# Order of the expert tiles within layer one's passes

## What was changed

Three things change in the list of places; no other line does. In passes 5, 8, 13 and 15 the expert with one tile stands before the expert with three tiles, and so its weights are also loaded first. Passes 10 and 11 held `r(0)` with four tiles, and `r(7)` and `r(8)` with two each; now pass 10 is `r(7)` and the first half of `r(0)`, and pass 11 the second half of `r(0)` and `r(8)`. The number of tiles of each place, the number of passes and the set of weights loaded stay the same.

```diff
-        runs1 = [(4, 4), (3, 3), (r(15), 1), (2, 3), (r(16), 1), (1, 3), (r(17), 1), (0, 3), (r(18), 1), (r(3), 3), (r(19), 1)]
-        runs1 += [(r(9), 2), (r(10), 2), (r(20), 1), (r(21), 1), (r(22), 1), (r(23), 1), (r(2), 3), (r(24), 1), (r(11), 2), (r(12), 2)]
-        runs1 += [(r(0), 4), (r(7), 2), (r(8), 2), (r(5), 2), (r(6), 2), (r(4), 3), (r(25), 1), (r(13), 2), (r(14), 2)]
-        runs1 += [(r(1), 3), (r(26), 1)]
+        runs1 = [(4, 4), (3, 3), (r(15), 1), (2, 3), (r(16), 1), (1, 3), (r(17), 1), (0, 3), (r(18), 1), (r(19), 1), (r(3), 3)]
+        runs1 += [(r(9), 2), (r(10), 2), (r(20), 1), (r(21), 1), (r(22), 1), (r(23), 1), (r(24), 1), (r(2), 3), (r(11), 2), (r(12), 2)]
+        runs1 += [(r(7), 2), (r(0), 4), (r(8), 2), (r(5), 2), (r(6), 2), (r(25), 1), (r(4), 3), (r(13), 2), (r(14), 2)]
+        runs1 += [(r(26), 1), (r(1), 3)]
```

## The program it belongs to

```python
def hier_moe(h, w_router_grp, w_router_exp, w_gate, w_up, w_down):
    ...
    combine = jnp.einsum('tk,tke->te', w_k, jax.nn.one_hot(expert_id, N_EXPERTS, dtype=f32)).astype(h.dtype)

    def expert_step(acc, ws):
        wg, wu, wd, gate_col = ws
        y = (jax.nn.silu(hf @ wg) * (hf @ wu)) @ wd
        return acc + gate_col[:, None] * y, None

    out, _ = lax.scan(expert_step, acc0, (w_gate, w_up, w_down, combine.T))
    return out.reshape(bsz, seq, d)
```

## Where the time went without the edit

| | |
|---|---|
| median of 3 executions | 1413.54 us (1413.31 to 1413.7) |
| profiled execution | 1413.25 us, span 1411.5 us, granted clock 0.98 |
| TensorE (PE) busy | 1324.4 us, 94% of the span |
| gate and up products of layer one (line 2199, mix_ps) | 434.7 to 672.5 us |
| idle of TensorE before line 2199, store, ended by a load of gate and up weights | 18.2 us, once |
| DMA traffic | 316 MB, mean 224 GB/s |

### Its profile

The page is one execution under the profiler, slowest core; times in us unless marked ns, Lnnn a source line. Parts: engine busy times, 40 slices in busy tenths (PEclk is TensorE's granted clock), DMA queues, the critical chain, the costliest instruction groups (busy, mean ns, idle before and its releaser), DMA issues. The chain is left out here.

```text
span 1411.5 us, 19360 instructions
## 1 busy us (share of the span) xinstructions
PE 1324.4 (94%) x7852; PEld 629.9 (45%) x7852; DVE 577.9 (41%) x1236; ACT 332.3 (24%) x574; POOL 117.3 (8%) x276
## 2 busy tenths in 40 slices
PE   4999999999998986698999999999999999999997
PEld 2555536864455332233474444444444553333332
DVE  7849545546664330121658972000123542111006
ACT  5522432423111110010455551110001111111113
POOL 4100000001000110111300015000000000100000
PEclk9999999999999997899999999999999999999999
DMA  9811111065736999999741111312028288999994
GB/s 374 338 61 60 60 60 50 14 225 194 304 141 264 368 424 424 422 424 390 298 179 60 60 59 60 112 67 75 0 71 345 96 326 316 419 391 424 388 420 191
DMA packets 40938, 316.00 MB, mean 224 GB/s; under 512 B 6910, under 2 KB 6918, under 8 KB 20880
## 3 DMA queue, kind: packets, MB, share of 16 engines
q1 hardware_dynamic: 32808, 296.34, 52.5%
q0 software_dynamic: 7584, 17.33, 3.2%
q10 hardware_dynamic: 456, 1.08, 0.2%
HBM read 302.11 MB, written 22.56 MB: 230 GB/s over the span
## 5 line engine op out<-in xcount | busy, mean ns | idle before, releaser
L2811 PE MATMUL mix_ps<-y_t,store 128*128 128x512 f32 (+1 forms) x640 | 249.7, 550 | 1.4 <-ACT y_t L2892 1.4
L2811 PEld LDWEIGHTS mix_ps<-y_t,store 128*128 128x128 f32 x640 | 121.4, 190 | 127.2 <-issue 124.0
L2199 PE MATMUL mix_ps<-store,par 128*32 128x512 f32 (+2 forms) x688 | 119.7, 615 | 30.7 <-DMA store<-in_gu 18.2
L2199 PE MATMUL m_ps<-store,par 128*32 128x512 f32 (+2 forms) x896 | 148.3, 594 | 0.0
L1121 PE MATMUL mix_ps<-y_t,store 128*128 128x512 f32 x320 | 142.7, 599 | 0.0
L1121 PEld LDWEIGHTS mix_ps<-y_t,store 128*128 128x128 f32 x320 | 59.2, 190 | 71.6 <-issue 70.7
L2199 PEld LDWEIGHTS m_ps<-store,par 128*32 128x32 f32 (+2 forms) x896 | 46.0, 119 | 81.7 <-issue 81.7
L2199 PEld LDWEIGHTS mix_ps<-store,par 128*32 128x32 f32 (+2 forms) x688 | 38.0, 123 | 96.4 <-issue 96.4
L3129 DVE TENSOR_TENSOR store<-store,m_ps 128x512 f32<-128x512 f32 x8 | 5.5, 687 | 183.5 <-PE m_ps L3113 183.5
L2339 DVE TENSOR_TENSOR m2r_a<-m2r_a,m_ps 128x256 f32<-128x256 f32 x22 | 9.3, 421 | 170.8 <-ACT m2r_a L2260 170.8
L2221 PE MATMUL m_ps<-store,m2r_a 128*32 128x512 f32 (+2 forms) x448 | 76.3, 595 | 1.0 <-ACT m2r_a L2264 0.6
(11 more groups left out here) (735 smaller groups left out, 1855.5 us busy)
## 6 DMA issues: line engine op xcount, KB each, us to landing
store<-in_gu SPq DMA_DIRECT2D x54, 2048.0 KB, 15.7
store<-in_dn SPq DMA_DIRECT2D x54, 1024.0 KB, 17.4
store<-in_w_in SPq DMA_DIRECT2D x14, 2048.0 KB, 11.1
store<-in_w_ada SPq DMA_DIRECT2D x12, 2048.0 KB, 9.6
mods<-in_gu SPq DMA_DIRECT2D x10, 2048.0 KB, 14.1
mods<-in_dn SPq DMA_DIRECT2D x10, 1024.0 KB, 18.4
store<-in_w_out SPq DMA_DIRECT2D x4, 2048.0 KB, 8.9
store<-y_rows SPq DMA_DIRECT2D x8, 1024.0 KB, 9.9
```

Of the source, the lines that this page charges most:

```text
L2199: last = pe.matmul(ps[who, 2 + j % 2, :], xt[:, k, who], w[:, k, :], start=(k == 0), stop=(k == KD - 1))
L2811: last = pe.matmul(pz[:, n % 4, cols], w[:, k, j * P:(j + 1) * P], m.a_t[:, k, cols], start=(k == 0), stop=(k == KD - 1))
```

## A guess before measuring

The prediction took layer one's expert stage to be bound by the weight stream at 422 to 424 GB/s. A 0.1 us gain absorbed before pass 14 and no new wait summed to 0, giving 1413.5 us, range 1412.4 to 1414.7.

## Timing with the edit

Run time stayed within half a per cent, down by 0.31%.

With the change the kernel took 1410.91 us in the median of 20 runs (1404.39 to 1416.56), against 1415.1 us for the kernel before in the median of 20 (1409.83 to 1420.43). The ratio is 0.9969 with a 95% interval of 0.9959 to 0.9980: 0.3% faster, 4.2 us between the medians. Single runs of either kernel scatter by 10 to 12 us, and the profiled run of after is the fourth slowest of its 20: 1413.08 us, span 1411.3 us, which is as long as the profiled span of before. So the two traces must be compared stretch by stretch and not by their ends.

A forecast was written before the change was run, and what follows sets the result against it.

The forecast's parts named there:

- No load and no byte removed, so nothing new to wait for: Layer one's expert stage: the diff removes no load or byte of the weight stream, so no new wait; 0 us.
- every unit keeps its slot: Weight loads of the expert stage: all units keep their place among six slots, each freed in the same pass.
- swapping a single-tile expert with its three-tile neighbour changes nothing that is waited for: Passes 5, 8, 13 and 15: a pass waits for both units before its first product, so swapping adds nothing.
- Only the four-tile expert acts, by about 0.1 us on TensorE: Pass 10 becomes two 64-wide experts: up 7.03 against 7.09 us, down 3.60 against 3.65, about 0.1 us.
- Pass 10 needs a second expert and still doesn't wait: Pass 10: second unit's up weights land about 584 us, needed 595.89; down weights about 611.5, needed 618.29; no wait.
- the forecast's route to a slower kernel: Pass 10: second unit lands late, TensorE stops and restarts at half clock; near 1417 us, chance of slower 0.04.
- A gain ahead of pass 14 disappears in the wait there: Before pass 14's up products: the 0.1 us gained disappears in TensorE's 4.89 us wait, read as weights landing.
- The sum of zero: Whole kernel: no new wait and the 0.1 us absorbed, so a total effect of 0; same 0.91.

The follow-up runs named there:

- split alone: Kernel before with only the four-tile expert laid across passes 10 and 11, single tiles still behind the three-tile experts: 1414.53 us, ratio 0.9995.

## Afterwards

### Why the prediction was wrong

**The cause.** The kernel became 0.3% faster (1410.91 against 1415.1 us, ratio 0.9969) because the rows that are gathered and scattered burden the 16 DMA engines evenly now. Layer one's expert stage is bound by the stream of expert weights, about 424 GB/s, and the row transfers run on the same engines: about 1886 transfers of 4 KB, the same number before and after. By the counts of tokens 1287 of them lay in partitions 0 to 63 and 599 in the other half; with the new places it is 974 and 912. From pass 2's up products to pass 14's the stage took 189.0 us before and 183.7 after. With the new places alone, loads in the old order, it took 183.8 us and the kernel had the whole gain (ratio 0.9964); with the new load order alone it took 188.9 us; and with the new places and load order, but the tokens of each tile filling its rows in line, the gain was gone (190.4 us, ratio 1.0007). In the traces of the kernels before and after, the stretch from pass 2 to the stage behind the experts became 5.9 us shorter, the medians only 4.2 us; with one trace of each kernel the difference stays open.

The second column counts the gathers and scatters from 430 to 690 us and supposes that partitions 0 to 63 and 64 to 127 belong to different engines and that in each half four neighbouring partitions, and the four that lie 32 on, share one. The third column is from one trace each; the ratio of the change goes by 20 runs of each kernel, the others by 12 against 35 of the kernel before.

| kernel | row transfers of the busiest engine | pass 2 to pass 14 | ratio to before |
|---|---|---|---|
| before | 171 | 189.0 us | 1 |
| new load order alone | 171 | 188.9 us | 1.0021 (1.0008 to 1.0035) |
| split alone | 157 | 187.0 us | 0.9995 (0.9982 to 1.0008) |
| the change | 136 | 183.7 us | 0.9969 (0.9959 to 0.9980) |
| new places, old load order | 136 | 183.8 us | 0.9964 (0.9951 to 0.9977) |
| the change, rows in line | 187 | 190.4 us | 1.0007 (0.9994 to 1.0021) |

From 171 to 136 transfers the stage lost 5.3 us, 0.15 us for each that the busiest engine no longer has. If only the transfers that begin inside the stretch are counted, the busiest engine has 141 before and 109 after, and the price is 0.17 us. A row of 4 KB costs an engine about that: its packet took 0.162 us on the mean. The price is taken from the kernels before and after. With the new load order alone, the split alone and the new places in the old order the stage follows the count at that price to 0.2 us; with rows in line, at 187 transfers, it is 1.0 us shorter than the price gives, and why stays open.

The supposed assignment is the one that the Trainium skill states on its page DMA: Bandwidth & Descriptors, section The descriptor swizzle. The runs agree with it, but indirectly, as the records name no engine: by the times of the stage, and by how many engines were still busy at the end. Before, where the assignment puts 149 to 171 row transfers on each of eight engines and 59 to 90 on the others, the busy share was 0.42 to 0.52 from 671 to 676 us, seven to eight engines; with rows in line, where it puts 187 and 166 on two engines and at most 144 on any other, it was 0.13 to 0.19 from 674 to 677 us, two to three engines.

**No load and no byte removed, so nothing new to wait for.** The counts held: in both traces 27 loads of gate and up weights and 27 of down weights from 430 to 700 us, and 7.73 MB of rows. By the code that allots the slots, the n-th load also takes the same slot, freed by the same pass; but two swapped experts exchange their slots, so "every unit keeps its slot" holds for the order of loads and not for the experts. The conclusion did not hold. It took 16 DMA engines for one pipe with one rate, so that equal bytes meant equal time. The failed step is "swapping a single-tile expert with its three-tile neighbour changes nothing that is waited for": it changes which partitions the filled rows lie in, and so how long the slowest engine needs for its part of each load. Forecast at nothing, the stage became 5.3 us shorter, 5.0 of them in four waits for weights, the largest ahead of pass 7's up products (18.20 to 16.58 us).

**Only the four-tile expert acts, by about 0.1 us on TensorE.** Wrong in which part acts. By the busiest engine's count the split accounts for 14 of the 35 transfers, and with it alone the stage took 187.0 us, 2.0 us less. The remaining 3.3 us, by difference, come with the swaps of the single tiles.

**Pass 10 needs a second expert and still doesn't wait.** Right. In the trace of after pass 10's up products begin at 598.18 us, directly behind the transposes that start at 597.82, and its down products at 620.06 without a wait, so the forecast's route to a slower kernel did not open.

**A gain ahead of pass 14 disappears in the wait there.** Half right. That wait absorbs what TensorE gains, but it is a wait for weights, and these now came earlier against the start of the stage; the wait itself shrank from 4.89 to 3.46 us. What was held to absorb a gain was its place.

**The sum of zero** stood on a steady rate of 422 to 424 GB/s. That was read rightly but says only that all engines had work. The less burdened engines presumably ran ahead into loads already queued (a load of gate and up weights took about 30 us from issue to landing), so the imbalance shows only at the end: before, between 660 and 675 us, the engines were busy for 0.73, 0.82 and 0.49 of the time while weights were still landing; after, for 0.98, 1.01 and 0.94. The base of the sum was off too: it was the median of three executions, 1413.54 us, and 20 gave 1415.1. With nothing gained the kernel would have come out above the stated range of 1412.4 to 1414.7, which was narrower than the scatter of single runs, 10 to 12 us.

### What to carry to other kernels

Where a stage is bound by DMA, count bytes and packets for each engine and not only for the core: a load that is spread over all engines is as late as its most burdened one, and here the indirect transfers of half-filled tiles burdened the engines by the partitions that the filled rows lay in. The sign of it in this profile was a busy share well under 1 at the end of a saturated stream while loads are still landing. In such a stage a change that only permutes rows, tiles or experts need not be neutral: here it was worth 5.3 of 189.0 us.

### What the runs showed of the hardware that was not expected

Executions of the same kernel scattered by 10 to 12 us, and part of it arises ahead of the passes changed here. In the traces of the six kernels pass 2's up products began between 462.28 and 470.07 us. The granted clock of TensorE shows one reason; here are 450 to 460 us before and then after (clock, DMA share and GB/s are the last three).

```profile
450.00:455.00 5.00, 2.32 (x21) 1.35 (x24) 1.58 (x7) 0.60 (x1) 0.99 (x1) 1.00 0.35 134
455.00:460.00 5.00, 5.00 (x52) 1.80 (x48) 0.01 (x1) 0.00 (x0) 0.00 (x0) 1.00 0.15 39
```
```profile
450.00:455.00 5.00, 1.28 (x4) 0.44 (x3) 0.00 (x0) 0.00 (x0) 0.31 (x1) 0.86 0.86 355
455.00:460.00 5.00, 4.22 (x20) 2.00 (x23) 1.58 (x7) 0.60 (x1) 0.99 (x1) 0.50 0.14 37
```

And its wait for the gathered rows of pass 1, again before and then after:

```profile
452.05 1.09 PE L2187 MATMUL mix_ps<-ident,y_t 128*128 128x128 f32 x8 [1.90 <-DMA y_t<-x_rows,m_token]
```
```profile
454.75 1.97 PE L2187 MATMUL mix_ps<-ident,y_t 128*128 128x128 f32 x8 [3.72 <-DMA y_t<-x_rows,m_token]
```

In the trace of after TensorE idled 3.72 us for these rows, where it was 1.90 before, and then ran at 0.50, the level of 1.2 GHz, while the kernel before was at 2.4 GHz there (its own low clock, 0.69 on the mean, lay at 445 to 450 us). The clock is only a part of the delay: pass 0's down products had already started 2.5 us later (447.36 against 444.88 us). So one trace of after reached pass 2 five microseconds late and won them back in the stage; a comparison of the two profiled spans alone would have found no difference. Why the kernel with the new load order alone was 0.2% slower as a whole stays open.
